# How the negated row maxima reach the queries in a two-layer hybrid attention kernel

## The chip, the cores and the metric

The kernel runs on 1 core of one Trainium2 chip. The metric is the device time of one execution in microseconds (us). Three runs of the kernel before took 954.34 to 958.46 us, median 957.71.

The engines are called by the profile's names: PE (TensorE, matmul), PEld (its weight loads), DVE (VectorE), ACT (ScalarE), POOL (GpSimd), SP (SyncE).

## The reference, cut to what matters

Two layers work on 256 context tokens and 512 latent tokens of width 1024 (fp32). Each layer mixes a gated linear attention (GLA), six heads of a latent attention (MLA) and six heads of a grouped-query attention (GQA). What the change touches is the softmax of the twelve attention heads:

```python
def attend(q, keys, vals, scale):
    s = jnp.einsum('bqhgd,bkhd->bhgqk', q, keys) * scale
    p = jax.nn.softmax(s.astype(jnp.float32), axis=-1).astype(vals.dtype)
    return jnp.einsum('bhgqk,bkhe->bqhge', p, vals)
```

A softmax subtracts each query's row maximum before the exponential. In layer 0 the 256 context queries attend to the 256 context keys, and the 512 latent queries to all 768 keys. In layer 1 only the latent queries are needed.

## The kernel before

Tokens lie in six tiles of 128 (`TILES = 6`): tiles 0 and 1 are the context, 2 to 5 the latents. `qbs(l)` lists the query blocks of a layer as (first query, number, keys): (0, 256, 256) and (256, 512, 768) in layer 0, only the second in layer 1. Every engine runs a queue written out by hand, and semaphores order the queues. `up` counts a step, `at` waits for it. PSUM has six banks that PE's work goes round: `open_` takes the next bank and waits until what lay in it six openings earlier is let go, `close` counts the step as "filled", and `let_go` names the reader that frees it.

**Maxima.** The scores are built with keys on the partitions (scores transposed), so a maximum over keys can't be taken from them. Rough scores with queries on the partitions are computed first for each tile (`maxes`, L1829, PE), and DVE reduces them (`maxima`, L1446 for a context tile, L1454 twice and then L1458 for the latent tiles). The result is `nmx[:, h % 2, :]`: 128 partitions, one column for each tile, holding the negated maxima.

**Their way to the queries.** The negated maxima enter the real scores as one more row of the contraction: the query operand (`q_hi` in MLA heads, `q_high` in GQA heads) has row 96, which holds the negated maximum of each query, and the key operand (`k_hi`, `k_low`) has ones there, written by POOL (L544, L596). For this the columns of `nmx` must become a row. In `max_rows` PE transposes each column by itself: `pe.transpose(p[0:1, ...], nmx[:, h % 2, t:t + 1], ident)`, L1838, six in layer 0 in two PSUM banks (one for each query block), four in layer 1. ACT copies each bank's row into row 96 (`neg_max`, L981) and counts `nm_row`. PE waits for `nm_row` of the query block before the block's first score unit.

**Order around it.** The loop over `heads` on PE does for head h: `project_q(h + 1)` (L1795, only while h + 1 < 6), the second last probability product of the former head (`flush(1)`, L1868), `max_rows(h)`, `project_k(h + 1)` (L1806; it does something for h = 1 and 3), the last product (`flush(0)`), and then the score units: 8 in layer 0 (two of 256 queries, six of 512), 6 in layer 1. A unit is three matmuls in MLA heads (L1915, L1916, L1917), two in GQA heads (L1921, L1923). Between the units stand the products with the values (L1868), parts of the GLA and of the modulation, and the rough scores of head h + 1. One L1868 of the source is two instructions in the trace.

ACT's queue for a head: `neg_max(h)` at the end of the former head's turn, then `head_in(h + 1)` (L902, L909: projected queries and keys out of PSUM) or `gqa_in(h + 1, 0)` (L928 and in even GQA heads L932: roundings), then one exponential for each unit (L1004), with the logarithm and exponential for the reciprocal of the former head's sums (L951, L953) behind the first. DVE's queue: `maxima(h)`, then `q_rope(h + 1)` (L1364, L1366, L1372) and `keys_rest` (L1383) in MLA heads, `normalise(h - 1)` (L1425, L1430), the GLA parts (L1335, L1339, L1345, L1351), the low parts of queries and keys, and `maxima(h + 1)`.

Of the kernel before, what the change touches and what calls it, by code (L numbers as in the profile page):

```python
# [220 lines left out]
def build(nc, tally, a, out):  # L221
    up, dma, at, let_go = tally.up, tally.dma, tally.at, tally.let_go
    with ExitStack() as ctx:
# [145 lines left out]
        def qbs(l):  # L369

            return ([(0, 256, 256)] if l < DEPTH - 1 else []) + [(256, 512, T)]
# [101 lines left out]
        def _(pool):  # L473
# [31 lines left out]
            for l in range(DEPTH):  # L505
# [36 lines left out]
                def head_ones(b):  # L542

                    pool.memset(k_hi[b][96:97, :].bitcast(F32), 1.0).then_inc(*up("kh_ones", l, b))  # L544
                    pool.wait_ge(*at("kr_rope", l))
                    pool.wait_ge(*at("act_proj", l, "small", CTX))
                    pool.wait_ge(*at("kh_ones", l, b))
                    pool.tensor_copy(k_hi[b][64:96, :], small[64:96, :]).then_inc(*up("kr_high", l, b))
                    pool.wait_ge(*at("kr_high", l, b))
                    pool.tensor_tensor(k_rest[b][64:96, :], small[64:96, :], k_hi[b][64:96, :].bitcast(F32),  # L550
                                       ALU.subtract).then_inc(*up("kr_rest", l, b))
# [40 lines left out]
                for g in range(2):  # L592
                    if g:
                        pool.wait_ge(*at("k_pad", l, 0, 1))
                    pool.memset(k_low[g][64:96, :].bitcast(F32), 0.0).then_inc(*up("k_pad", l, g, 0))
                    pool.memset(k_low[g][96:97, :].bitcast(F32), 1.0).then_inc(*up("k_pad", l, g, 1))  # L596
                pool.wait_ge(*at("k_pad", l, 1, 1))
# [36 lines left out]
        def _(act):  # L634
# [67 lines left out]
            for l in range(DEPTH):  # L702
# [273 lines left out]

                def neg_max(h):
                    for q0, nq, nk in qbs(l):
                        act.wait_ge(*at("filled", "nm", l, h, q0))
                        queries = (q_hi if h < MLA_H else q_high)[h % 2]  # L980
                        act.activation(queries[96:97, q0:q0 + nq], ps("nm", l, h, q0)[0:1, 0:nq], ACT.Copy)\  # L981
                            .then_inc(*up("nm_row", l, h, q0))
                        let_go(("nm", l, h, q0), "nm_row", l, h, q0)

                head_in(0)
# [4 lines left out]
                recips = [] if l == 0 else [(0, heads[-1], 256)]  # L990
                neg_max(0)
                for h in heads:
# [7 lines left out]
                    for j, (q0, nq, kt) in enumerate(todo):  # L1000
# [38 lines left out]
                        if j == 3 and len(qbs(l)) == 2:  # L1039
                            recip(h, *qbs(l)[0][:2])  # L1040
                    if more:
                        neg_max(h + 1)

# [12 lines left out]
        def _(dve):  # L1056
# [92 lines left out]
            for l in range(DEPTH):  # L1149
# [283 lines left out]
                def maxima(h, tile=None, former=None):  # L1433
                    if h >= 2:
                        dve.wait_ge(*at("filled", "nm", l, h - 2, 256))
                    elif l:
                        dve.wait_ge(*at("filled", "nm", l - 1, 10 + h, 256))
                    for q0, nq, nk in qbs(l):
# [19 lines left out]
                    dve.tensor_reduce(nmx[:, h % 2, 2:TILES], mxp[:, 2:TILES, :], AX, ALU.max, negate=True)\  # L1458
                        .then_inc(*up("neg_max", l, h))

                def gate_bias(l, b):
# [23 lines left out]
                queries_rest(0)  # L1485
                maxima(0)
                for h in heads:
                    if h + 1 < MLA_H:
# [19 lines left out]
                    if h + 1 < len(heads):  # L1508
                        maxima(h + 1, tile, h)
                    elif len(qbs(l)) == 2:  # L1510
                        normalise(h, *qbs(l)[0][:2])
# [42 lines left out]
        def _(pe):  # L1554
# [109 lines left out]
            for l in range(DEPTH):  # L1664
# [167 lines left out]
                def max_rows(h):  # L1832
                    pe.wait_ge(*at("neg_max", l, h))
                    for q0, nq, nk in qbs(l):
                        p = open_("nm", l, h, q0)
                        for j in range(nq // P):
                            t = q0 // P + j
                            mm = pe.transpose(p[0:1, P * j:P * j + P], nmx[:, h % 2, t:t + 1], ident)  # L1838
                        close(mm, "nm", l, h, q0)

# [45 lines left out]
                for h in heads:  # L1886
# [13 lines left out]
                    for j, (q0, nq, kt, nkt) in enumerate(units):  # L1900
# [12 lines left out]
                        if h < MLA_H:  # L1913
                            hi, rest = q_hi[h % 2], q_rest[h % 2]
                            pe.matmul(p[:, 0:nq], k_rest[h % 3][0:96, keys], hi[0:96, queries], start=True, stop=False)  # L1915
                            pe.matmul(p[:, 0:nq], k_hi[h % 3][0:97, keys], hi[0:97, queries], start=False, stop=False)  # L1916
                            mm = pe.matmul(p[:, 0:nq], k_hi[h % 3][0:96, keys], rest[0:96, queries], start=False,  # L1917
                                           stop=True)
                        else:
                            g = (h - MLA_H) // 3  # L1920
                            pe.matmul(p[:, 0:nq], k_twice[g][:, keys], q_both[h % 2][:, queries], start=True,  # L1921
                                      stop=False)
                            mm = pe.matmul(p[:, 0:nq], k_low[g][0:97, keys], q_high[h % 2][0:97, queries],  # L1923
                                           start=False, stop=True)
# [113 lines left out]
```

## Time and profile before

| | value |
|---|---|
| runs, median (lowest to highest) | 957.71 us (954.34 to 958.46) |
| profiled execution, its own time | 957.99 us |
| its span | 956.2 us |
| PE busy | 911.3 us, 4607 matmuls |
| DVE busy | 508.1 us, 893 instructions |
| ACT busy | 432.6 us, 809 instructions |
| POOL busy | 160.6 us, 193 instructions |
| attention stage of layer 0, of layer 1 | about 262 to 478 us, about 727 to 904 us |

The span is the time between the first and the last instruction that the profile shows; the profiled execution's own time is 1.8 us longer. Matmuls are pipelined: a group's duration counts from its start to the end of its pipeline, so the distance between two starts is the better measure of what one costs PE. A number in brackets behind a row is how long the engine stood idle before it, and "<-" names what ended that.

### The profile page before, as it was taken

How to read it: one execution, taken by the hardware profiler on the slowest of the kernel's cores; microseconds unless marked ns; L12 is line 12 of the kernel's file. 1: busy time of each engine (PE TensorE's matmuls, PEld its weight loads, DVE VectorE, ACT ScalarE, POOL GpSimd, SP SyncE). 2: the span in 40 equal slices, each digit the busy share in tenths (PEclk: the TensorE clock that was granted, in tenths of full speed). 3: DMA queues.
4: the chain of work that ended last, by engine and by line, in shares of the span. 5: the costliest groups of instructions: out<-in, count | busy, mean ns of one | idle time of the engine just before them, and what ended most of it. 6: DMA issues, size and time to landing. Idle time of an engine off the chain costs nothing.

```text
span 956.2 us, 12848 instructions
## 1 busy us (share of the span) xinstructions
PE 911.3 (95%) x4607; PEld 665.2 (70%) x4607; DVE 508.1 (53%) x893; ACT 432.6 (45%) x809; POOL 160.6 (17%) x193
## 2 busy tenths in 40 slices
PE   4799999999999999899999999999999999899995
PEld 3488889888666666555588887889775656445584
DVE  4455424533547676756534655553646767455524
ACT  5434434321334545666831745543324445556712
POOL 1020000001442223002162000000026311002150
PEclk9899999999999999999999999999999999999998
DMA  9740230320202222222027102321401000222022
GB/s 342 276 125 22 50 83 22 89 66 2 88 1 88 89 88 88 89 91 86 1 77 215 65 22 67 92 64 42 113 23 67 1 1 1 89 88 89 1 110 89
DMA packets 67869, 74.21 MB, mean 78 GB/s; under 512 B 6148, under 2 KB 47456, under 8 KB 67680
## 3 DMA queue, kind: packets, MB, share of 16 engines
q1 hardware_dynamic: 61392, 60.24, 19.9%
q0 software_dynamic: 4016, 12.77, 3.8%
q8 instruction: 40, 0.66, 0.3%
q10 hardware_dynamic: 2400, 0.38, 0.2%
q14 instruction: 21, 0.17, 0.1%
HBM read 69.18 MB, written 4.19 MB: 77 GB/s over the span
## 4 chain that ended last, share of the span: by engine, by line
PE 85%; DVE 6%; ACT 4%; issue 3%; POOL 1%; ACTq 1%; DVEq 0%; POOLq 0%
PE pv L1868 12%; PE bank L1640 10%; PE bank L1641 9%; PE bank L1642 9%; PE bank L1954 4%; PE bank L1956 4%; PE bank L1955 4%; PE bank L1829 4%; PE bank L1795 2%; PE bank L1921 2%; PE bank L1915 2%; PE bank L1687 2%; PE bank L1686 2%; PE bank L1688 2%; PE bank L1591 2%
## 5 line engine op out<-in xcount | busy, mean ns | idle before, releaser
L1640 PE MATMUL bank<-hA_parts,W_parts 128*128 128x512 f32 (+1 forms) x480 | 174.6, 364 | 5.1 <-DVE h_low_parts L1155 5.1
L1641 PE MATMUL bank<-hA_parts,W_parts 128*128 128x512 f32 (+1 forms) x496 | 174.5, 352 | 0.0
L1004 ACT ACTIVATE hA<-bank 128x512 f32<-128x512 f32 (+1 forms) x168 | 93.3, 562 | 89.6 <-PE bank L1917 65.3
L1454 DVE TENSOR_REDUCE mxp<-bank 128x1 f32<-128x384 f32 x192 | 96.0, 551 | 33.7 <-PE bank L1829 33.2
L1640 PEld LDWEIGHTS bank<-hA_parts,W_parts 128*128 128x128 f32 x480 | 92.4, 192 | 22.4 <-issue 10.8
L1642 PE MATMUL bank<-h_low_parts,W_parts 128*128 128x512 f32 (+1 forms) x300 | 106.0, 353 | 0.0
L1641 PEld LDWEIGHTS bank<-hA_parts,W_parts 128*128 128x128 f32 x496 | 95.4, 192 | 13.2 <-issue 1.9
L1868 PE MATMUL pv<-hA,vg 128*128 128x512 f32 (+1 forms) x168 | 81.8, 571 | 4.4 <-ACT hA L1004 4.3
L1163 DVE TENSOR_TENSOR W_parts<-W,W_parts 128x1024 fp32r<-128x1024 f32 x43 | 52.5, 1222 | 36.7 <-ACT W_parts L711 36.7
L1868 PE MATMUL pv<-hA,h_low 128*128 128x512 f32 (+1 forms) x144 | 69.3, 562 | 0.0
L711 ACT ACTIVATE W_parts<-W 128x1024 fp32r<-128x1024 f32 x43 | 45.3, 1057 | 41.2 <-DMA W<-in_w_in 40.7
L1642 PEld LDWEIGHTS bank<-h_low_parts,W_parts 128*128 128x128 f32 x300 | 57.7, 192 | 7.7
L1955 PE MATMUL bank<-W_parts,hA_parts 128*128 128x512 f32 x160 | 62.3, 389 | 0.0
L1425 DVE SCALAR_TENSOR_TENSOR hA<-pv,hA 64x512 f32<-64x512 f32 (+1 forms) x36 | 21.6, 599 | 65.4 <-ACT hA L953 65.2
L802 ACT ACTIVATE tz<-bank 128x512 f32<-128x512 f32 (+1 forms) x24 | 12.6, 526 | 84.2 <-PE bank L1642 84.2
L692 ACT ACTIVATE tz<-XA 128x1024 f32<-128x1024 f32 x16 | 16.9, 1056 | 72.9 <-DVE XA L1534 72.9
L1829 PE MATMUL bank<-W_parts 96*128 96x384 f32 (+1 forms) x108 | 44.3, 492 | 1.2 <-DVE glaqk L1326 1.0
L1211 DVE SCALAR_TENSOR_TENSOR YA<-tz,bank 128x512 f32<-128x512 f32 (+1 forms) x24 | 14.4, 598 | 57.6 <-ACT tz L802 57.6
L1529 DVE TENSOR_TENSOR rt<-bank,cqkv 128x512 f32<-128x512 f32 x20 | 13.8, 688 | 54.5 <-DMA XA<-in_x 19.4
L1868 PEld LDWEIGHTS pv<-hA,vg 128*128 128x128 f32 x168 | 29.5, 190 | 18.4 <-issue 8.0
L1642 PE MATMUL bank<-rounded,W_parts 128*128 128x512 f32 (+1 forms) x120 | 42.1, 350 | 0.0
L532 POOL TENSOR_TENSOR XA<-XA,con 128x512 f32<-128x512 f32 x10 | 12.9, 1287 | 151.6 <-DVE XA L1308 78.3
(291 smaller groups left out, 1914.3 us busy)
## 6 DMA issues: line engine op xcount, KB each, us to landing
W<-in_w_in SPq DMA_DIRECT2D x39, 512.0 KB, 4.1
W<-in_w_mod SPq DMA_DIRECT2D x8, 2048.0 KB, 8.1
W<-in_w_out SPq DMA_DIRECT2D x4, 2048.0 KB, 8.0
gqk<-in_w_mod SPq DMA_DIRECT2D x2, 1536.0 KB, 9.9
cqkv<-in_w_mod SPq DMA_DIRECT2D x2, 1536.0 KB, 14.2
XA<-in_x SPq DMA_DIRECT2D x4, 512.0 KB, 7.4
XA<-in_x POOLq DMA_DIRECT2D x4, 512.0 KB, 6.8
x_between_layers<-XA POOLq DMA_DIRECT2D x4, 512.0 KB, 3.0
```

The costliest lines, as they stand in the source:

```text
L711: act.activation(unit_parts(l, u)[0], w_units[:, 0, slot], ACT.Copy).then_inc(*up("w_high", l, u))
L1004: act.activation(prob[slot % 4][:, 0:nq], ps("sc", l, h, q0, kt)[:, 0:nq], ACT.Exp, scale=MLA_SCALE if h < MLA_H else GQA_SCALE)\
L1163: dve.tensor_tensor(rest, w_units[:, 0, slot], high.bitcast(F32), ALU.subtract)\
L1454: dve.tensor_reduce(mxp[:, t, half:half + 1], ps("mx", l, h, q0, t, half)[:, 0:384], AX, ALU.max).then_inc(*up("part_max", l, h, q0, t, half))
L1640: pe.matmul(p[:, 0:c[1]], high[:, k, :], h_hi[:, k, toks], start=(k == 0), stop=False)
L1641: pe.matmul(p[:, 0:c[1]], low[:, k, :], h_hi[:, k, toks], start=False, stop=False)
L1642: mm = pe.matmul(p[:, 0:c[1]], high[:, k, :], h_lo[k][:, toks], start=False, stop=(k == KD - 1))
L1829: close(pe.matmul(p[:, 0:n], q[:, t * P:t * P + P], k[:, n * half:n * half + n], start=True, stop=True), "mx", l, h, q0, t, half)
L1868: mm = pe.matmul(pv_banks[i % 2][:, 0:nq], v, prob[sl % 4][:, 0:nq], start=(kt == 0), stop=(kt == nkt - 1))
L1954: pe.matmul(p[:], hi, w_hi[n][k], start=(k == 0), stop=False)
L1955: pe.matmul(p[:], hi, w_lo[:, i % 2, k, :], start=False, stop=False)
L1956: mm = pe.matmul(p[:], lo, w_hi[n][k], start=False, stop=(k == KD - 1))
```

## The change

The six columns of `nmx` are transposed at once into six rows of one PSUM bank. DVE then multiplies these rows with columns of the identity: for query tile t only row t keeps its values and the other five become zero. The result goes to rows 96 to 101 of the queries, and the keys have six rows of ones there. ACT's `neg_max` is gone; a `max_rows` on DVE follows each `maxima`. DVE does the product once for each query block, two in layer 0 (256 and 512 columns) and one in layer 1 (512 columns).

```diff
-                    pool.memset(k_hi[b][96:97, :].bitcast(F32), 1.0).then_inc(*up("kh_ones", l, b))
+                    pool.memset(k_hi[b][96:96 + TILES, :].bitcast(F32), 1.0).then_inc(*up("kh_ones", l, b))
...
-                    pool.memset(k_low[g][96:97, :].bitcast(F32), 1.0).then_inc(*up("k_pad", l, g, 1))
+                    pool.memset(k_low[g][96:96 + TILES, :].bitcast(F32), 1.0).then_inc(*up("k_pad", l, g, 1))
...
-                def neg_max(h):
-                    for q0, nq, nk in qbs(l):
-                        act.wait_ge(*at("filled", "nm", l, h, q0))
-                        queries = (q_hi if h < MLA_H else q_high)[h % 2]
-                        act.activation(queries[96:97, q0:q0 + nq], ps("nm", l, h, q0)[0:1, 0:nq], ACT.Copy)\
-                            .then_inc(*up("nm_row", l, h, q0))
-                        let_go(("nm", l, h, q0), "nm_row", l, h, q0)
...
+                def max_rows(h):
+
+                    queries = (q_hi if h < MLA_H else q_high)[h % 2]
+                    dve.wait_ge(*at("filled", "nm", l, h))
+                    for q0, nq, nk in qbs(l):
+                        own = slice(q0 // P, (q0 + nq) // P)
+                        shape = [TILES, nq // P, P]
+                        dve.tensor_tensor(queries[96:96 + TILES, q0:q0 + nq].rearrange("r (t q) -> r t q", q=P),
+                                          ps("nm", l, h)[0:TILES, 0:P].unsqueeze(1).broadcast_to(shape),
+                                          ident[0:TILES, own].unsqueeze(2).broadcast_to(shape), ALU.mult)\
+                            .then_inc(*up("nm_row", l, h, q0))
+                    let_go(("nm", l, h), "nm_row", l, h, 256)
...
                     if h + 1 < len(heads):
                         maxima(h + 1, tile, h)
+                        max_rows(h + 1)
...
                 def max_rows(h):
                     pe.wait_ge(*at("neg_max", l, h))
-                    for q0, nq, nk in qbs(l):
-                        p = open_("nm", l, h, q0)
-                        for j in range(nq // P):
-                            t = q0 // P + j
-                            mm = pe.transpose(p[0:1, P * j:P * j + P], nmx[:, h % 2, t:t + 1], ident)
-                        close(mm, "nm", l, h, q0)
+                    p = open_("nm", l, h)
+                    close(pe.transpose(p[0:TILES, 0:P], nmx[:, h % 2, :], ident), "nm", l, h)
...
-                            pe.matmul(p[:, 0:nq], k_hi[h % 3][0:97, keys], hi[0:97, queries], start=False, stop=False)
+                            pe.matmul(p[:, 0:nq], k_hi[h % 3][0:96 + TILES, keys], hi[0:96 + TILES, queries], start=False, stop=False)
...
-                            mm = pe.matmul(p[:, 0:nq], k_low[g][0:97, keys], q_high[h % 2][0:97, queries],
+                            mm = pe.matmul(p[:, 0:nq], k_low[g][0:96 + TILES, keys], q_high[h % 2][0:96 + TILES, queries],
```

DVE's call for the first head, `max_rows(0)` behind `maxima(0)`, is added in the same way, and the waits in `maxima` for the transposes two heads back name the one bank.

## Rows read from the trace of the kernel before

**Rows 1.** The page, busy share of each engine and the chain that ended last.
```profile
PE 911.3 (95%) x4607; PEld 665.2 (70%) x4607; DVE 508.1 (53%) x893; ACT 432.6 (45%) x809; POOL 160.6 (17%) x193
...
PE 85%; DVE 6%; ACT 4%; issue 3%; POOL 1%; ACTq 1%; DVEq 0%; POOLq 0%
```

**Rows 2.** Waits of PE, 262 to 478 us: us in total, times, longest.
```profile
PE pv L1868 <- ACT hA L1004: 3.4, 5, 1.2
PE bank L1838 <- DVE nmx L1458: 1.9, 7, 0.3
```

**Rows 3.** Timeline, a border of layer 0: start us, us, engine, line.
```profile
376.23 0.16 DVE L1458 TENSOR_REDUCE nmx<-mxp 128x4 f32<-128x8 f32 x1
...
376.45 0.82 PE L1838 MATMUL bank<-con,nmx 128*1 128x128 f32 x6 [0.27 <-DVE nmx L1458]
376.87 1.02 ACT L981 ACTIVATE W_parts<-bank 1x256 fp32r<-1x256 f32 x2 [2.13 <-PE bank L1838]
...
377.10 1.02 PE L1868 MATMUL pv<-hA,tz 128*128 128x512 f32 x2
377.54 0.19 PEld L1915 LDWEIGHTS bank<-W_parts,hA_parts 96*128 96x128 f32 x1 [0.24 <-ACT W_parts L981]
...
380.32 0.68 DVE L1425 SCALAR_TENSOR_TENSOR hA<-pv,hA 64x512 f32<-64x512 f32 x1 [3.92 <-ACT hA L953]
```

**Rows 4.** Timeline, a border of layer 1.
```profile
814.94 0.60 PE L1838 MATMUL bank<-con,nmx 128*1 128x128 f32 x4 [0.27 <-DVE nmx L1458]
...
815.37 1.02 PE L1868 MATMUL pv<-hA,tz 128*128 128x512 f32 x2
...
816.21 0.19 PEld L1915 LDWEIGHTS bank<-W_parts,hA_parts 96*128 96x128 f32 x1 [0.64 <-ACT W_parts L981]
...
816.54 0.40 PE L1916 MATMUL bank<-W_parts 97*128 97x512 f32 x1
```

**Rows 5.** Groups by line and form, whole span: busy us, mean ns; idle before.
```profile
L1916 PEld LDWEIGHTS bank<-W_parts 97*128 97x128 f32 x84 | 16.1, 191 | 1.8 <-issue 1.7
...
L1838 PEld LDWEIGHTS bank<-con,nmx 128*1 128x1 f32 x120 | 8.9, 83 | 23.1 <-DVE nmx L1458 15.4 <-issue 5.8
...
L1364 DVE TENSOR_TENSOR rt<-bank,con 32x512 f32<-32x512 f32 x12 | 8.3, 695 | 45.7 <-ACT hA L902 45.7
...
L1921 PEld LDWEIGHTS bank<-hA_parts,wuq_parts 128*128 128x128 f32 x42 | 7.9, 188 | 6.2 <-issue 3.4 <-ACT hA_parts L981 2.6
...
L1351 DVE SCALAR_TENSOR_TENSOR YA<-bank,vth,YA 128x256 f32<-128x256 f32 x10 | 4.8, 479 | 0.2
...
L1345 DVE TENSOR_TENSOR sq<-sq,ss 128x256 f32<-128x256 f32 x10 | 4.3, 425 | 0.1
```

**Rows 6.** One line's instructions: count, duration ns min/median/max, first and last start.
```profile
L981 ACT ACTIVATE W_parts<-bank x18: 371/584/584, 266.8 to 815.6; 1x512 fp32r<-1x512 f32 x12, 1x256 fp32r<-1x256 f32 x6
...
L1335 DVE TENSOR_TENSOR sq<-sq x10: 425/1124/1253, 272.6 to 793.2; 128x256 f32<-128x256 f32 x10
...
L1425 DVE SCALAR_TENSOR_TENSOR hA<-pv,hA x36: 404/683/697, 276.9 to 904.6; 64x512 f32<-64x512 f32 x24, 64x256 f32<-64x256 f32 x12
```

**Rows 7.** Timeline, the border at 440 us, layer 0.
```profile
440.78 1.02 ACT L981 ACTIVATE hA_parts<-bank 1x256 fp32r<-1x256 f32 x2 [1.62 <-PE bank L1838]
...
443.31 0.36 ACT L1004 ACTIVATE hA<-bank 128x256 f32<-128x256 f32 x1
...
443.82 0.67 PE L1868 MATMUL pv<-hA,vg 128*128 128x256 f32 x2 [0.83 <-ACT hA L1004]
```

**Rows 8.** Timeline, GpSimd, layer 0.
```profile
369.15 0.73 POOL L595 MEMSET wuq_parts<- 32x768 f32 x1
369.94 0.73 POOL L596 MEMSET wuq_parts<- 1x768 f32 x1
```

**Rows 9.** Windows: us, each engine's busy us (instructions), PEclk, DMA share, GB/s.
```profile
441.00:455.00 14.00, 12.43 (x50) 7.56 (x49) 8.06 (x16) 11.25 (x22) 5.03 (x4) 1.00 0.01 2
...
819.00:825.00 6.00, 4.02 (x12) 2.39 (x11) 4.77 (x8) 4.05 (x8) 0.00 (x0) 0.81 0.01 1
```

More of the change, by code:

```diff
@@ L990, in _ @@
                 recips = [] if l == 0 else [(0, heads[-1], 256)]
-                neg_max(0)
                 for h in heads:
@@ L1040, in _ @@
                             recip(h, *qbs(l)[0][:2])
-                    if more:
-                        neg_max(h + 1)
                 y_high((2, 3))
@@ L1434, in maxima @@
                     if h >= 2:
-                        dve.wait_ge(*at("filled", "nm", l, h - 2, 256))
+                        dve.wait_ge(*at("filled", "nm", l, h - 2))
                     elif l:
-                        dve.wait_ge(*at("filled", "nm", l - 1, 10 + h, 256))
+                        dve.wait_ge(*at("filled", "nm", l - 1, 10 + h))
                     for q0, nq, nk in qbs(l):
@@ L1486, in _ @@
                 maxima(0)
+                max_rows(0)
                 for h in heads:
```

## The prediction

> **What bounds the kernel now.** I read the page's busy shares and its chain first. TensorE (PE) is busy 95% of the span and carries 85% of the chain that ended last, while VectorE (DVE, 53%) and ScalarE (ACT, 45%) have room on average [rows 1]. The reader is to see there that time on PE is time of the kernel. The change sits in the attention stages, some 262 to 478 us in layer 0 and 727 to 904 us in layer 1, so I read next what PE waits for in the first of them: 5 times for an exponential on ACT (3.4 us together) and 7 times for the negated maxima (1.9 us), little in 216 us [rows 2]. PE sets the pace there, with exceptions that lie at or right behind the border between two heads. Then I read one border of each layer on the timeline [rows 3, 4], because there the order in which a few instructions end decides.
>
> A border goes so: DVE ends the maxima (L1458), PE does 6 (layer 0) or 4 (layer 1) transposes (L1838), then the last probability product of the former head (L1868, two instructions), then the scores of the new head, whose first weight load (L1915) waits for the row that ACT copies (L981).
>
> **PE's own saving.** The 120 transposes become 24, one for each head and layer. In layer 0 the six start at 376.45 and the next product at 377.10: 0.65 us, 0.11 for each [rows 3]. In layer 1 the four take from 814.94 to 815.37, 0.43 us, again 0.11 [rows 4]. One transpose streams the same 128x128 identity, with six columns loaded in place of one. Loads of 1 column take 83 ns and of 128 columns 188 to 191 [rows 5], so the one transpose costs between 0.11 and 0.19; I take 0.11, as six columns are nearest to one. Saved: 0.54 us at a border of layer 0, 0.32 in layer 1.
>
> **The new way of the row.** Before, ACT starts its first copy in layer 0 at 376.87, which is 0.11 for the second transpose plus 0.31 until its reader runs. It takes 0.37 us for 256 columns [rows 6], and the load that waits for it stands at 377.54, just when PE comes to it anyway [rows 3]. After, there is one transpose, 0.31 until DVE starts, and a product over 6 partitions of 256 columns; its duration isn't in the trace. The nearest rows: 256 columns with an input in PSUM take 0.48 (L1351), with a stride-0 operand 0.42 (L1345); 512 columns with an input in PSUM and a constant table beside it take 0.69 (L1364) [rows 5]; the slowest two-input row of 256 columns is L1335's 1.25 [rows 6]. I take 0.45 and 0.69, as a PSUM input beside a table is this product's shape. Bounds: 0.40 (L1425's lower end) and 1.25 for 256 columns, 0.68 and 1.5 for 512 (0.69 plus L1335's excess of 0.8).
>
> With T the start of the first transpose, and 0.06 us from a DVE end to a PE load (L1458 ends at 376.39, the transposes stand at 376.45 [rows 3]):
> - Layer 0, a border with L1868 between: PE is free at T + 0.11 + 0.86 = T + 0.97 (two products of 0.43 each: the load behind the first stands at 377.54, 0.44 after 377.10). The row allows the load at T + 0.31 + 0.45 + 0.06 = T + 0.82 and the matmul some 0.10 later, T + 0.92. Hidden, with 0.05 to spare. All of 0.54 is gained at 11 borders: 5.9 us. The second product, of 512 columns, ends at T + 1.45; the scores that need it come after two shorter ones and over a microsecond later.
> - Layer 0, first head: nothing lies between. Before, the row was there at T + 0.42 + 0.37 + 0.06 = T + 0.85, now at T + 0.82. Nothing gained.
> - Layer 1 has only the 512-column product: matmul at T + 0.31 + 0.69 + 0.06 + 0.10 = T + 1.16, later than PE's T + 0.97. Before, its load stood 0.64 us waiting for ACT and began at 816.21, and the first score matmul ran at about T + 1.37 with T = 814.94 (816.21 to 816.54 hold the 0.10 that I give a load and the 0.23 that this matmul streamed) [rows 4]. Gained: 0.21, at 10 borders 2.1. The first head, with nothing between, gains the same 0.2 (T + 1.28 before by the same steps, T + 1.06 now) and is one of the ten. At two borders (heads 1 and 3) the key projection L1806 lies between and hides the row: 2 x 0.32 = 0.6. Layer 1: 2.7 us.
>
> **What DVE's new place in its queue costs.** The product stands behind the maxima and waits for a transpose that PE issues behind the query projection in heads 0 to 4. Queued behind it are the rotation L1364 with the keys' rests, or the normalisation L1425. Both stood idle anyway: L1364 for 45.7 us in its 12 instances until ACT's L902, which ran behind L981 [rows 5], and L1425 for 3.92 until L953 [rows 3]. L902 can now run as soon as its projection is there, and L1364 follows the products at about T + 1.5, where it came behind L981 (over at T + 1.44) and then L902. PE waits for neither, so I put this at 0; with the cover gone it would be the products' 1.1 us at a border. DVE gets 12 x (0.45 + 0.69) + 12 x 0.69 = 22 us more of work, in stretches where it stood.
>
> **What ACT gets back.** ACT loses 12 x 0.371 + 24 x 0.584 = 18.5 us [rows 6]. That is time only where PE waits for ACT. The border at 440 shows it: L981 held ACT's queue until the transposes came, two roundings (L928, L932) ran behind it, the first exponential came at 443.31, 1.5 us after L981 was over, and PE stood 0.83 us for it [rows 7]. The roundings wait for nothing late, and would now fill the 1.62 us that ACT stood before L981: the 0.83 goes, and some 0.2 of the next. Of the 3.4 us of [rows 2] the longest, 1.2, stands at the head from 394, where one rounding of the two follows L981: 0.3, and the same at the head from 455. Sum 1.5 us, an estimate (bounds 0 and 2.5).
>
> **Edits at nothing.** The memsets write six partitions in place of one: 32 and 1 take the same 0.73 us [rows 8]. The score matmuls contract 102 rows in place of 97: a load of 128 rows (L1921) takes 188 ns, one of 97 rows (L1916) 191 [rows 5]; if more rows did cost, the bound is below 0.01 us each. Layer 0 opens 12 PSUM banks fewer; a later opening then waits for an older group, never a newer one. The bank is let go at T + 1.45, as before (ACT's copies ended at T + 1.44). No DMA is moved.
>
> **Sum.** 5.9 + 2.7 + 1.5 = 10.1 us. The profiled execution took 957.99 us (span 956.2 and 1.8 around it), so 947.9; it lies 0.3 above the median of the runs, 957.71, which would give 947.6. I forecast 948.
>
> **A rule of the skill.** L1335, with both inputs in SBUF, takes 425 to 1253 ns, the long ones while GpSimd multiplies; L1425, with one input in PSUM, keeps to 404 to 697 [rows 6]. The Trainium skill (SBUF — State Buffer, section Who interferes with whom) says that a DVE instruction with at most one SBUF input does not contend with GpSimd, and that one with two does when GpSimd reads. By this rule the product (PSUM and the identity in SBUF) never takes L1335's rate and the sum stays at 10; were it treated as one with two, rival 3 would hold.
>
> **Rivals.**
> 1. The row is late: a wait takes the place of the one removed. The product takes 0.70 and 0.95. Layer 0 then has its matmul at T + 1.17 against T + 1.51 before: 0.34 x 11 = 3.7, less 0.2 at the first head. Layer 1: T + 1.42 against T + 1.37, -0.5 in all, +0.6 at the two others. With 1.0 from ACT: 4.6 gained, 953. For it: the margin of 0.05 is thin, and no row has a stride-0 operand beside a PSUM read. Against: L1364 and L1345 each show one half of it at full speed.
> 2. ACT sets the pace in the second half of layer 0, busy 11.25 of 14 us at 441 to 455 [rows 9]. If those six heads are ACT's, their 6 x 0.54 = 3.2 us are lost and the 1.5 too: 5.4 gained, 952.5; with a late row as well, 955. Against: PE waits for ACT only 3.4 us in the stage, and ACT is the engine relieved.
> 3. Slower: the product takes L1335's slow rate, 1.25 and 1.5. Place: the first score load of each head. Layer 0: T + 1.72 against T + 1.51, -0.2 x 11, and -0.8 at the first head; layer 1: T + 1.97 against T + 1.37, -0.6 x 10, and +0.6. Together -8.4: 966. It decides from a product of 1.04 us in layer 0 and 0.90 in layer 1. Against: L1425 isn't slowed.
> 4. More is gained: in layer 1 PE's granted clock was 0.81 in the mean at 819 to 825 us, with PE busy 4.02 of 6 us [rows 9]; it had stood for ACT's L928. If ACT gets there sooner, up to those 2 us come back: 946. That rounding starts from an exponential that PE releases, so I don't expect it.
>
> **Chances.** Forecast with rival 4, 945 to 950.5: 0.66. Rival 1: 0.13. Rival 2: 0.12. Rival 3: 0.05. Unseen: 0.04. About 0.5% (4.8 us, so 952.9 and 962.5) is what a measurement of this kernel can tell from no change; half of rivals 1 and 2 falls within it. Faster: 0.66 + 0.06 + 0.06 + 0.02 = 0.80; same 0.13; slower 0.07. The range takes in rivals 1 and 2 and most of the spread of single runs (954.3 to 958.5 before): 944.5 to 954.5.
>
> **What would show it.** Right: 24 transposes; L1868 0.11 us behind them; no stand of the score loads for DVE in layer 0 and one of about 0.2 us in layer 1; products of 0.45 and 0.69; no stand before L1868 in the head from 440. Wrong: a product above 0.55 us for 256 columns, PE waiting for it in layer 0, rotation or normalisation later than before, or PE waiting at the maxima (L1829) for a bank.

## The result, and the profile after

The changed kernel took 945.0 us (median of 4 runs, 943.85 to 946.4); four runs of the kernel before beside it took 954.34 to 958.46, median 956.77. The ratio is 0.987 with a 95% interval of 0.9856 to 0.9884: 11.8 us are gone, where 10.1 were forecast. The profiled execution's own time is 946.4 us and its span 944.5, where those of before were 957.99 and 956.2: 11.7 us between the two spans.

From the page after, busy shares and chain [rows 1]:

```profile
PE 900.5 (95%) x4511; PEld 657.7 (70%) x4511; DVE 530.3 (56%) x929; ACT 416.2 (44%) x773; POOL 161.1 (17%) x193
...
PE 87%; DVE 5%; ACT 3%; issue 2%; POOL 1%; ACTq 1%; DVEq 0%; POOLq 0%
```

PE has 96 matmuls fewer, DVE 36 instructions and 22.2 us more, ACT 36 instructions and 16.4 us fewer. PE still makes the time.

The transposes, their loads, and the products; each row has count, shortest, median and longest ns [rows 5, 6]:

```profile
L1839 PEld LDWEIGHTS bank<-con,nmx x24: 82/84/86, 266.1 to 881.5; 128*6 128x6 f32 x24
L1839 PE MATMUL bank<-con,nmx x24: 272/273/275, 266.5 to 881.5; 128*6 128x128 f32 x24
...
L1457 DVE TENSOR_TENSOR W_parts<-bank,con x18: 416/674/684, 266.8 to 807.0; 6x512 fp32r<-6x512 f32 x12, 6x256 fp32r<-6x256 f32 x6
```

(Another 18 products, to the other operand, show the same three times.) A load of six columns takes what one of one column took (84 ns against 83). A product takes 0.42 us (256 columns) and 0.68 (512); forecast were 0.45 and 0.69.

Timeline, a border of layer 0 after the change [rows 3]:

```profile
373.46 0.16 DVE L1447 TENSOR_REDUCE nmx<-mxp 128x4 f32<-128x8 f32 x1
373.67 0.08 PEld L1839 LDWEIGHTS bank<-con,nmx 128*6 128x6 f32 x1 [1.10 <-DVE nmx L1447]
373.67 0.27 PE L1839 MATMUL bank<-con,nmx 128*6 128x128 f32 x1 [0.28 <-DVE nmx L1447]
...
373.78 1.02 PE L1868 MATMUL pv<-hA,tz 128*128 128x512 f32 x2
373.98 1.01 DVE L1457 TENSOR_TENSOR W_parts<-bank,con 6x256 fp32r<-6x256 f32 x2 [0.37 <-PE bank L1839]
374.45 0.19 PEld L1915 LDWEIGHTS bank<-W_parts,hA_parts 96*128 96x128 f32 x1 [0.47 <-DVE W_parts L1457]
```

With T = 373.67 the probability product starts at T + 0.11, the row's product at T + 0.31, and the score load at T + 0.78, before PE is free at T + 0.97. The row is hidden.

Timeline, a border of layer 1 after the change [rows 4]:

```profile
806.67 0.27 PE L1839 MATMUL bank<-con,nmx 128*6 128x128 f32 x1 [0.28 <-DVE nmx L1447]
...
806.78 1.02 PE L1868 MATMUL pv<-hA,tz 128*128 128x512 f32 x2
806.98 0.68 DVE L1457 TENSOR_TENSOR W_parts<-bank,con 6x512 fp32r<-6x512 f32 x1 [0.37 <-PE bank L1839]
807.72 0.19 PEld L1915 LDWEIGHTS bank<-W_parts,hA_parts 96*128 96x128 f32 x1 [0.74 <-DVE W_parts L1457]
...
808.06 0.40 PE L1916 MATMUL bank<-W_parts 102*128 102x512 f32 x1
```

Here the load comes at T + 1.05, after PE is free at T + 0.97: DVE's row sets the start, as forecast.

Waits of PE after, 262 to 478 us [rows 2], all its groups:

```profile
PE pv L1868 <- ACT hA L995: 2.4, 4, 1.1
PE bank L1839 <- DVE nmx L1447: 1.9, 7, 0.3
PE bank L1833 <- ACT hA L995: 1.0, 1, 1.0
PE bank L1915 <- DVE W_parts L1457: 0.5, 1, 0.5
```

The last group is new. It is the first head, where nothing lies between the transpose and the scores: PE is through with its transposes sooner and stands for the row. Of the same view before, the two groups that are gone:

```profile
PE bank L1829 <- DVE glaqk L1326: 0.4, 1, 0.4
PE bank L1614 <- DVE cumA L1469: 0.2, 1, 0.2
```

The best map of the gain is the distance from the first transpose of one head to that of the next. I took each head's first transpose load from the two traces (12 in each layer); the differences, in us, against what the prediction had for that stretch:

```
stretch from head ..               before    after    gained   forecast
start of the span to layer 0, 0    265.99   266.10     -0.11    -
layer 0, 0                          19.49    18.87      0.62    0
layer 0, 1 to 5                    108.39   105.56      2.83    2.7
layer 0, 6, 7, 8, 9, 10             73.74    69.18      4.56    2.7 + ACT 1.5
   of these, 9                      13.99    12.49      1.50    0.54 + 0.9
layer 0, 11, to the output L1954    11.23    10.68      0.55    0.54
L1954 to layer 1                   251.64   252.92     -1.28    0
layer 1, 0                          17.00    17.02     -0.02    0.2
layer 1, 1 and 3 (L1810 between)    37.45    36.76      0.69    0.6
layer 1, 2, 4, 6 to 10              92.39    90.60      1.79    1.5
layer 1, 5                          15.62    13.79      1.83    0.2
layer 1, 11, to the end             63.26    63.02      0.24    0.2
sum                                956.20   944.50     11.70   10.1
```

Two lines hold something of the clock's, which I keep apart from the change. In the profile after, PE's granted clock fell to 0.50 (1.2 GHz) between the layers; the profile before has no fall there. Columns as in rows 9:

```profile
583.00:584.00 1.00, 1.00 (x4) 0.61 (x4) 1.00 (x3) 0.97 (x2) 0.00 (x0) 0.93 0.00 0
584.00:585.00 1.00, 1.00 (x4) 0.81 (x3) 0.68 (x2) 1.00 (x2) 0.00 (x0) 0.50 0.00 0
```

PE counts as busy there, but just before the fall it ran eight small matmuls in 2.8 us, from 580.53 on:

```profile
580.53 2.84 PE L1709 MATMUL bank<-small,wa 32*128 32x256 f32 x8
```

The profile before runs the same eight in the same 2.84 us, at 588.95 (L1705 there), without a fall behind them. It has its fall in layer 1 instead [rows 9], in the stretch of head 5, which lasted 15.62 us there and 13.99 in a later profile with the same code in layer 1 (layer0_only, below) and no fall: 1.63 us. Between the layers a later profile without a fall took 1.31 less than the one after (262.29 against 263.60, rounding_early). Apart from both falls the change gained 11.70 - 1.63 + 1.31 = 11.4 us: 8.6 in layer 0 (forecast 7.4) and 2.9 in layer 1 (forecast 2.7). That the falls aren't the change's is argued: the one in layer 1 is there in three profiles of kernels with the whole change (product twice, third product, wait later, all below) and missing in three others (after, and both with ACT held); the one between the layers stands in every profile with the change but the three with the roundings earlier, so that the change makes it more likely isn't ruled out.

### The profile page after: what moved, and what is told of

Read it like the earlier page. It is cut to its first block, busy times and chain, and to the rows that moved or that the text cites. A ratio compares the mean times of both kernels' runs of the same rounds, so it can differ in the third digit from the quotient of the medians.

```text
span 944.5 us, 12656 instructions
## 1 busy us (share of the span) xinstructions
PE 900.5 (95%) x4511; PEld 657.7 (70%) x4511; DVE 530.3 (56%) x929; ACT 416.2 (44%) x773; POOL 161.1 (17%) x193
## 4 chain that ended last, share of the span: by engine, by line
PE 87%; DVE 5%; ACT 3%; issue 2%; POOL 1%; ACTq 1%; DVEq 0%; POOLq 0%
PE pv L1868 12%; PE bank L1644 10%; PE bank L1646 10%; PE bank L1645 10%; PE bank L1956 4%; PE bank L1954 4%; PE bank L1955 4%; PE bank L1833 4%; PE bank L1799 2%; PE bank L1921 2%; PE bank L1915 2%; PE bank L1691 2%; PE bank L1690 2%; PE bank L1692 2%; PE bank L1595 2%
```

## Experiments

Each was timed beside the kernel before. "Stretch" is the distance used in the table above, read from each profile.

**More transposes.** The changed kernel with PE's transposes put back to six and four for each head, each of six columns.

```diff
+                    for j in range(sum(nq // P for _, nq, _ in qbs(l)) - 1):
+                        pe.transpose(p[0:TILES, 128 * (1 + j % 3):128 * (2 + j % 3)], nmx[:, h % 2, :], ident)
```

> The changed kernel with 5 (layer 0) or 3 (layer 1) more transposes a head in front of the one that counts, written to columns of the same bank that nothing reads. ACT's relief and DVE's product stay. Theory P (the gain is PE's own time, 0.107 us for each transpose taken out): 96 x 0.107 = 10.3 us come back, ratio to before 0.997 to 1.000, some 954 to 956 us. Rival Q (most of the gain comes from the queues: ACT freed of the row copy): only a few us come back, 946 to 949.

Measured: 957.6 us, ratio 0.9996 (0.9982 to 1.0009). The whole gain is gone. In layer 0 the stretches of heads 1 to 5 are back at 108.42 us, 0.57 more for each than after the change, those of heads 6 to 10 at 71.89, 0.54 more for each. In layer 1 the ten stretches without head 5 take 147.27, 0.4 more than before the change: DVE's product takes 0.68 us where ACT's copy took 0.58 [rows 6], both behind four transposes. So the gain hangs on the transposes that PE is spared. What ACT gets back without them is 73.74 - 71.89 = 1.85 us, all of it in heads 6 to 10.

**Rows on DVE.** The kernel before, with ACT's copy as a DVE copy in the place where the change has its product.

```diff
-                        act.activation(queries[96:97, q0:q0 + nq], ps("nm", l, h, q0)[0:1, 0:nq], ACT.Copy)\
+                        dve.tensor_copy(queries[96:97, q0:q0 + nq], ps("nm", l, h, q0)[0:1, 0:nq])\
```

> The kernel before with one thing moved: the row copies out of PSUM are done by DVE (one partition, no mask) where the product stands in the changed kernel; the 120 transposes, one row of the queries, 97 rows of contraction stay. P: PE's work is unchanged; ACT's relief gives 2.5 to 3 us, the slower copy (0.68 against 0.58 us) takes back 0.1 us at ten borders of layer 1: 1.5 to 3 us gained, ratio about 0.998. Q: most of the 11.8 us gained, ratio about 0.99.

Measured: 956.73 us, ratio 0.9996 (0.9981 to 1.001). The median shows nothing of the 1.5 to 3 us that were expected, and its interval reaches only to 1.8. The span was 952.7, but 2.2 of its 3.5 us lie ahead of the first transpose (263.8 against 266.0 us), where the granted clock was higher (0.70 against 0.50 at 31 to 35 us, 1.00 against 0.60 at 88 to 92). The stretches say more: heads 6 to 10 of layer 0 gain 1.87, as in the run before, the ten of layer 1 lose 0.43, every other stretch is as before. The copies in its trace:

```profile
L1455 DVE CAST W_parts<-bank x18: 418/683/684, 264.7 to 811.7; 1x512 fp32r<-1x512 f32 x12, 1x256 fp32r<-1x256 f32 x6
```

So a copy of one row from PSUM takes DVE what the masked product of six rows takes (418 and 683 against 416 and 674 to 684): mask and broadcast cost nothing here, and moving the row to DVE by itself is worth about 1.4 us, too little for the medians to tell.

**Product twice.** The change, with every product made twice in turn, the second counted as the row.

```diff
+                        for twice_ in range(2):
+                            if twice_:
+                                dve.wait_ge(*at("nm_first", l, h, q0))
+                            dve.tensor_tensor(queries[96:96 + TILES, q0:q0 + nq] ...
+                                .then_inc(*up("nm_row" if twice_ else "nm_first", l, h, q0))
```

> The changed kernel with DVE's masked product done twice in a row, the second behind the first. It asks where the row is on the path. P: row ready 0.03 to 0.2 us before PE in layer 0 and after it in layer 1: doubled, it costs 0.3 us at nine borders of layer 0, 0.45 at its first head and the whole 0.7 at ten borders of layer 1, in all 10 to 11 us, ratio about 0.998. Rival S (the row is hidden in both layers): under 3 us, ratio below 0.990.

Measured: 956.68 us, ratio 1.0003 (0.9991 to 1.0014): a row later by one product costs all of the gain, a little more than expected. The border in its timeline:

```profile
372.62 0.27 PE L1842 MATMUL bank<-con,nmx 128*6 128x128 f32 x1 [0.27 <-DVE nmx L1447]
...
372.93 2.18 DVE L1460 TENSOR_TENSOR W_parts<-bank,con 6x256 fp32r<-6x256 f32 x4 [0.37 <-PE bank L1842]
373.85 0.19 PEld L1918 LDWEIGHTS bank<-W_parts,hA_parts 96*128 96x128 f32 x1 [0.93 <-DVE W_parts L1460]
```

The load stands at T + 1.23, 0.45 later than after the change, where PE was free at T + 0.97. In layer 0 this costs 0.36 to 0.39 us in each of eight heads, so the row had some 0.08 to spare; it costs 0.61 in head 0 and nothing in heads 1 and 3, where the key projection lies between. In layer 1 the ten stretches lose 5.2 us: 0.7 in each of seven, 0.2 in head 0, nothing in heads 1 and 3. There the row has nothing to spare.

**Layer 0 only.** The change in layer 0, the old way in layer 1 (the memsets write six rows in both).

> The change in layer 0 only; layer 1 keeps four transposes, ACT's copy and 97 rows. By the steps between the transposes of neighbouring heads, layer 0's share of the gain is 8.6 us and layer 1's 2.9 without the clock's falls. P: 8.6 gained, ratio 0.991, some 948.5. Rival (the gain is spread by something common to both layers, or layer 1 carries more, as the profiles with their clock falls read, 4.5): ratio above 0.992.

Measured: 949.24 us beside 956.57, ratio 0.9927 (0.991 to 0.9945), 7.3 us gained where 8.6 were expected. The ratio by itself lies in the rival's range (above 0.992), and its interval takes in the expected 0.991, so the medians don't decide. The stretches do: layer 0 is the changed kernel's (193.64 us for heads 0 to 10, there 193.61) and layer 1 the old one's (146.85 for the ten, there 146.84). The two layers' gains are independent.

**ACT held.** The changed kernel, in which ACT still waits for each head's transpose and then copies columns of a constant table to a spare row that nothing reads (three times 256 columns in layer 0, 1.31 us; two in layer 1). This puts ACT's queue back to about where it was, and no one waits for the copies. (The row is short because memory is: a first form with a spare row of 512 columns needed 2048 B for each partition where 1328 were left, and so has no time.)

```diff
+                def held(h):
+                    act.wait_ge(*at("filled", "nm", l, h))
+                    for q0, nq, nk in qbs(l):
+                        for part in range(nq // 256):
...
+                            act.activation(spare[0:1, 0:256], con[0:1, 0:256], ACT.Copy).then_inc(*up("held", l, h, q0, part))
```

> The changed kernel in which ACT still waits for the transpose at each border and then makes copies of about the former length (one partition, pieces of 256 columns) into a tile that nothing reads. P: the part of the gain that comes from ACT's queue comes back, by the steps between heads 0.22, 0.43, 0.96 and 0.25 at four borders of layer 0 and up to 0.5 at its first head: 2 to 2.5 us, ratio 0.989 to 0.990. Rival (the queues are worth nothing once PE is shorter): 0.987.

Measured: 953.58 us, ratio 0.9961 (0.9948 to 0.9974): 7.6 us of span are back, three times the 2 to 2.5 expected. Waits of PE, 262 to 480 us:

```profile
PE pv L1882 <- ACT hA L1007: 5.3, 7, 1.4
PE bank L1853 <- DVE nmx L1461: 1.9, 7, 0.3
PE bank L1847 <- ACT hA L1007: 1.0, 1, 1.0
PE bank L1626 <- ACT cumA L664: 1.0, 2, 0.5
PE bank L1632 <- DVE cumA L1485: 0.7, 2, 0.4
```

The hold was too long by 0.3 us against the 1.02 that L981 took [rows 3], so I repeated it shorter.

**ACT held, shorter.** As before, with one copy of 256 and one of 328 columns in layer 0: 0.92 us, a little less than L981.

```diff
-                        for part in range(nq // 256):
+                        for part in range(1):
...
+                            act.activation(spare[0:1, 0:min(nq, 328)], con[0:1, 0:min(nq, 328)], ACT.Copy) ...
```

> As the kernel with ACT held (three copies of 256 columns, 1.31 us in layer 0, where the row copies took 1.02), but with one copy of 256 and one of 328 columns, about 0.95 us. Theory T (in layer 0 ACT's chain and PE's chain were nearly tied at the even borders and the GQA heads, so that each edit alone gains little and the two together gain most): 5 us and more still come back, ratio 0.992 to 0.995, and the distances at borders 6 to 10 stay within 0.2 of 14.3, 15.9, 15.8, 13.7, 13.1. Rival U (what came back with 1.31 us was the 0.3 us that the hold was too long): 2 to 3 us come back, 0.989 to 0.990.

Measured: 949.94 us, ratio 0.9914 (0.99 to 0.9929), 3.8 us of span back, between the two theories: theory T wanted 5 us and more, rival U 2 to 3. Heads 1 to 5 of layer 0 keep their whole gain (105.54 us, after 105.56), layer 1 too (144.41 against 144.38). What is back lies in head 0 (19.55, the 19.49 of before) and in heads 6 to 10: 72.28, so of 4.56 only 1.46 stays. Four of these five stretches came as theory T had them, that of head 8 0.4 shorter (15.43 against 15.8). Its waits of PE:

```profile
PE pv L1882 <- ACT hA L1007: 4.2, 7, 1.2
PE bank L1853 <- DVE nmx L1461: 1.9, 7, 0.3
PE bank L1847 <- ACT hA L1007: 1.0, 1, 1.0
PE bank L1929 <- DVE W_parts L1471: 0.5, 1, 0.5
PE bank L1847 <- DVE glaqk L1329: 0.4, 1, 0.4
```

and the head that begins at 437 us in it:

```profile
437.11 0.92 ACT L986 ACTIVATE spare<-con 1x256 f32<-1x256 f32 x2 [1.51 <-PE bank L1853]
...
437.94 0.83 ACT L930 ACTIVATE hA_parts<-gqk 64x768 fp32r<-64x768 f32 x1
...
438.67 0.82 ACT L934 ACTIVATE rounded<-gqk 128x768 fp32r<-128x768 f32 x1
439.40 0.36 ACT L1007 ACTIVATE hA<-bank 128x256 f32<-128x256 f32 x1
...
439.90 0.46 PE L1882 MATMUL pv<-hA,vg 128*128 128x256 f32 x1 [1.00 <-ACT hA L1007]
```

This is the border of rows 7 again, with a stand of 1.00 in place of 0.83: PE has saved its transposes and gives them back to ACT. How far ACT decides is seen from when a head's first exponential starts behind its first transpose, in us, and from the stretch that goes with it:

```
                            first exponential        stretch of head
                            6, 8, 10    7, 9         6      7      8      9      10
before                      2.2         2.95         14.46  16.24  15.81  13.99  13.25
rows on DVE                 1.95        1.95         14.24  15.81  15.81  13.03  13.00
ACT held (1.31 us)          2.40        3.00         14.64  16.28  15.81  14.03  13.44
ACT held, shorter (0.92)    2.01        2.61         14.28  15.88  15.43  13.65  13.05
after                       1.41        1.41         13.69  15.27  15.27  12.49  12.47
```

Between the two holds, exponential and stretch move together, by 0.39 us each in every head (0.36 to 0.40). In these runs ACT's chain (hold, roundings, first exponential) sets the stretch. But neither hold ends where L981 ended, which was 1.44 us behind the first transpose: the long one ends 0.18 later, the short one 0.20 earlier, as it is shorter and starts behind one transpose instead of two. So the 1.46 that the short hold leaves of the gain is for the most part ACT's time and not PE's. An estimate for a hold that puts the exponential back to its old place (2.2 and 2.95), read between the two runs: 14.46, 16.23, 15.63, 13.98 and 13.25, which is 0.2 us in all below the kernel before. No run has exactly this hold.

In heads 6 to 10, then, relieving ACT alone is worth 1.85, PE alone some 0.2 by this estimate and no more than 1.46, both 4.56. Before the change ACT's chain was the longer one in heads 6, 7, 9 and 10 (by 0.22, 0.43, 0.96 and 0.25, the gains of rows on DVE), PE's in head 8. In head 0 either alone is worth nothing and both 0.62.

**Three edits past the change.** The waits that were left pointed at three things, and each was tried: PE standing for the maxima at each border (0.28 in the timelines above), one stand of 2.0 us for a rounding (L928) in the last MLA head of layer 1, and the row itself in layer 1.

*A third product kept back.* PE keeps three probability products back behind a head's last unit, from head 4 on, so that one more lies in front of the maxima.

```diff
-                        flush(2)
+                        flush(3 if 4 <= h < heads[-1] and j + 1 == len(units) else 2)
```

> The changed kernel in which PE, in the last score unit of heads 4 to 10, leaves three products with the values outstanding instead of two, so that two of them stand between the last rough scores and the transpose. P: the 0.44 us that PE stands there for the negated maxima (DVE needs 1.3 us behind the last rough scores, one product covers 0.86) goes at 14 borders: 6.2 us, ratio 0.980 to 0.982, some 939. Rival (the exponentials or the banks of the next head come late instead): within 1.5 us of the changed kernel.

Measured: 939.63 us, ratio 0.9825 (0.9809 to 0.9841), 5.4 us below the changed kernel where 6.2 were expected. In layer 0 heads 4, 5 and 7 to 10 gain 0.4 to 0.9 each, and head 6 loses 0.1.

*Roundings earlier.* ACT makes the first two of the four roundings for head 6 at the top of head 5's turn, where they came behind its first two exponentials; DVE's copy `k_twice` for the first group moves ahead of the normalisation.

```diff
+                        else:
+                            gqa_in(h + 1, 0)
+                            gqa_in(h + 1, 1)
...
-                        if h + 1 == MLA_H and j < 4:
+                        if h + 1 == MLA_H and 2 <= j < 4:
...
+                    if h + 1 == MLA_H:
+                        twofold_keys(0)
```

> The changed kernel in which ACT does the first two parts of the first GQA head's roundings (L922, L928, in layer 1 L932) ahead of the exponentials of head 5, where the row copy used to hold its queue, and DVE writes its half of those keys ahead of the normalisation. P: the wait of 1.98 us in layer 1 goes, and the clock's fall of 1.6 us that three of four profiles show behind it, and about 1.0 in layer 0: 2.5 to 4 us, ratio about 0.984. Rival (the exponentials of head 5 come late by the same amount): no change, 0.987.

Measured: 941.52 us, ratio 0.9846 (0.9831 to 0.9861), as expected: head 5 goes from 16.86 to 15.50 us in layer 0 and from 13.79 to 11.73 in layer 1. No other head moves.

*Both.*

> Both edits together, at different places of PE's order. P: the sum, 8 to 10 us below the changed kernel, ratio 0.977 to 0.979, 935 to 937. Rival: they share the same stand at the border into head 6 and add up to 1 us less.

Measured: 935.79 us, ratio 0.9787 (0.9772 to 0.9802). They add up: 5.4 and 3.5 us below the changed kernel's 945.0 alone, 9.2 together.

*The wait one matmul later.* The MLA score unit's first matmul (L1915) doesn't read rows 96 to 101; the wait for the row goes behind it. Same edit for the two of a GQA unit. On top of both:

```diff
                         if kt == 0:
-                            pe.wait_ge(*at("nm_row", l, h, q0))
...
                             pe.matmul(p[:, 0:nq], k_rest[h % 3][0:96, keys], hi[0:96, queries], start=True, stop=False)
+                            if kt == 0:
+                                pe.wait_ge(*at("nm_row", l, h, q0))
```

> The kernel with both edits (third product, roundings early), and PE's wait for the row moved behind the first matmul of a head's first score unit, which reads rows 0 to 95 (or the 128 rows of the other operand) and not the row. P: in layer 1 the row comes 0.1 us after PE at nine or ten borders and 0.2 us at the first head; this goes: 1.0 to 1.3 us, ratio about 0.9775, 934.6. In layer 0 nothing but 0.1 at its first head. Rival (the row was hidden): no change, 0.9787.

Measured: 933.93 us beside 957.65, ratio 0.9759 (0.9745 to 0.9772), the fastest of all. The stretches of layer 1 sum to 1.44 us less than with both alone. Its border:

```profile
800.04 0.27 PE L1848 MATMUL bank<-con,nmx 128*6 128x128 f32 x1
...
800.15 1.02 PE L1877 MATMUL pv<-hA,tz 128*128 128x512 f32 x2
800.35 0.68 DVE L1464 TENSOR_TENSOR W_parts<-bank,con 6x512 fp32r<-6x512 f32 x1 [0.80 <-PE bank L1848]
800.58 0.19 PEld L1923 LDWEIGHTS bank<-W_parts,hA_parts 96*128 96x128 f32 x1 [0.24 <-issue]
...
801.09 0.19 PEld L1926 LDWEIGHTS bank<-W_parts 102*128 102x128 f32 x1 [0.31 <-DVE W_parts L1464]
```

The transposes no longer stand for the maxima, the first score load follows at T + 0.54, and only the second (L1926) waits for the row, to T + 1.05 as before.

*The same edit on the changed kernel alone.*

> The changed kernel with that one edit alone. P: 1.0 to 1.3 us below it, 944 against 945, ratio about 0.986; the distance between the transposes of neighbouring heads of layer 1 falls from 17.02, 17.03, 11.86, 13.87 by 0.1 each. Rival: the distances stay.

Measured: 945.22 us beside 957.65, ratio 0.9873 (0.9856 to 0.989), no different from the change. The median misses the 1.0 to 1.3 us that were expected. Its stretches have them: the ten of layer 1 fall by 1.27 us, though not by 0.1 each but by 0.16 to 0.23 in seven of them and by nothing in heads 0, 1 and 3. Its one profile has a clock fall in head 5 there (15.16 us against 13.79), and a gain of 1.3 is no larger than such a fall, so it can hide it in the median.

## Why the prediction came out as it did

The mechanism was right for PE's own time and for the row, and the sign with it; the sum was 1.3 us short of the 11.4 that the change gained apart from the clock. What failed is the step that put DVE's new place in its queue at 0 and, with it, the size of what ACT gets back: these fell short by 0.62 us in the first head of layer 0 and by 0.43 in the head from 408. The median lies further off, 945.0 against 948, and for 1.4 us of that the change does nothing: the profiled execution is the slowest of the four (946.4). That 945.0 still touches the range of the forecast with rival 4 (945 to 950.5) is luck, as that rival's cause didn't happen. Step by step:

- **PE's own saving.** 0.54 at a border of layer 0: right in size, but in heads 6 to 10 only together with ACT's relief (below). Heads 1 to 5 gained 0.57 each and head 11 gained 0.55; the one transpose, which I had left open between 0.11 and 0.19 us, costs 0.11 (373.67 to 373.78).
- **The new way of the row.** Products of 0.42 and 0.68 against 0.45 and 0.69; the stride-0 operand beside a PSUM read costs nothing here (rows on DVE). The margin in layer 0, "0.05 to spare", was 0.08. So rival 1 (late row, 953) was near: a product 0.1 us longer would have begun it, and the product made twice shows where it leads, 956.7. Rival 3 (966) falls with the product's longest time, 684 ns.
- **Layer 1.** "Gained: 0.21" at a border: nine gained 0.25 in the mean (0.20 to 0.45), the two with the projection 0.35 (forecast 0.32). That the first head "gains the same 0.2" failed. PE came 0.2 earlier and stood for GpSimd instead, 6.0 us into the head in both traces; before, and then after:

```profile
736.50 1.14 PE L1759 MATMUL bank<-XA 64*128 64x256 f32 x8 [0.55 <-POOL XA L525]
```

```profile
729.35 1.14 PE L1763 MATMUL bank<-XA 64*128 64x256 f32 x8 [0.80 <-POOL XA L525]
```

- **Layer 0, first head.** "Nothing gained" failed: 0.62. I had priced only the way of the row, which was indeed a tie. But DVE no longer waits for ACT's L902 behind L981 before it rotates: the rotation that stood at 268.77 us starts at 267.88, all that DVE does behind it follows, and the mask L1326, for which PE stood 0.40, is there in time.

```profile
276.47 0.41 PE L1829 MATMUL bank<-W_parts 96*128 96x384 f32 x1 [0.40 <-DVE glaqk L1326]
```

  The step that failed is "PE waits for neither, so I put this at 0": I looked for a loss there and did not ask for a gain. That group stood in the view of waits that I read, and I passed over it. Each hold on ACT brings the stand back (0.4, and the stretch is 19.5 again). In the run with the rows on DVE alone it stays, and in the one with more transposes it is gone and the stretch still takes 19.48: there the load that waits for the row stands 1.75 us behind the first transpose load, where it stood at 1.27 before and 1.21 after. The rest of the 0.62 can be followed from load to load. 0.06 is the row itself. Another 0.2 is there by the first unit of the second block (the load L1915 stands 4.31 behind the first transpose load before, and 4.01 after, as a stand of 0.16 ahead of it is gone; what ended that stand the trace doesn't name). The mask brings it to 0.6.
- **What ACT gets back.** 1.5 forecast (0.9 in the head from 440, 0.3 in each of two others); 1.85 measured with PE's saving taken out, and 1.86 beyond 0.54 a head in the change itself. The head from 440 was right: the 0.83 is gone, the first exponential comes 1.41 us behind the transposes where it came 2.94 behind, and the stretch gained 1.50. Heads 6 and 10 got 0.2 each where 0.3 was forecast. Missed was the head from 408, 0.97 gained against 0.54. There the gate bias hung on ACT: L953, the normalisation, DVE's L1469, then PE's L1614 all come earlier, and this wait is gone; before:

```profile
415.19 1.10 PE L1614 MATMUL bank<-cumA,con 128*128 128x512 f32 x2 [0.17 <-DVE cumA L1469]
```

- **Rival 2** (ACT sets the pace in six heads, 952.5) did not happen, yet its premise was nearly true of the kernel before: in four of the heads ACT's chain was the longer one, and where ACT keeps the time it had, nearly all of PE's saving in heads 6 to 10 is lost (953.58 us with the long hold, 949.94 with the short one). The evidence named against it ("ACT is the engine relieved") was what decided. The sum "5.9 + 2.7 + 1.5" reads as if its terms were independent; the first is paid in full only because the third is.
- **Rival 4** (the clock behind the stand for L928) happened in the numbers and not by its cause: the stand is 1.98 us long after the change as well, and the clock stayed up behind it. Falls of the same size turn up elsewhere, which takes the gain back in one profile and gives it in the next. I take this for the spread of executions, about 1.5 us for a fall; the kernel before alone spreads from 954.3 to 958.5 us, with a mean granted clock of 0.996 at the one end and 0.989 at the other.
- **The rule of the Trainium skill** (SBUF — State Buffer, section Who interferes with whom: a DVE instruction with one SBUF input does not contend with GpSimd) held. In the kernel after, the product at 724.04 us lay for 0.39 us beside a GpSimd subtraction of two SBUF operands (L550, 722.63 to 724.43) and took 684 ns, where its like took 682 to 684. With the third product kept back the overlap is 0.47 us, and the time is the same:

```profile
853.58 1.26 POOL L607 TENSOR_TENSOR W_parts<-W,glav_parts 128x512 fp32r<-128x512 f32 x1 [39.04 <-ACT glav_parts L969]
854.37 0.68 DVE L1457 TENSOR_TENSOR hA_parts<-bank,con 6x512 fp32r<-6x512 f32 x1 [0.68 <-PE bank L1839]
```

## What to carry to other kernels

When work moves off an engine, list everything behind it in its queue, and for each item who waits for it in the view of waits, down to the entries of 0.2 us; two of the misses here were such entries, and the third a stand that took the place of a gain. Where two engines' chains are nearly as long as each other, price the relief of both together: here ACT's alone was worth 1.85, PE's alone some 0.2 (at most 1.46), both 4.56. When an edit stands in for time that was taken away, compare where it ends and not only how long it is: 0.2 us of difference in five heads was most of the 1.46. And compare by the distance between the same instruction of neighbouring loop turns: it showed steps of 0.2 us, where the interval of such a median is 1.3 us either way.

## What was not expected of the hardware

- In the profile after, the granted clock fell to 0.50 (1.2 GHz) between 584 and 587 us, right behind eight matmuls of 32 rows; five profiles (before, rows on DVE, roundings earlier, both, wait one later) run the same eight without a fall. A fall in layer 1 appeared behind the 2 us stand for L928 in six profiles (before, more transposes, rows on DVE, product twice, third product, wait later on the changed kernel) and not in four others with the same stand (after, layer 0 only, both with ACT held). Each cost 1.3 to 1.6 us. A third place is the first 93 us: there three profiles have fewer and shorter falls (rows on DVE, product twice, third product) and reach the first transpose at 263.6 to 263.8 us, and the others at 265.6 to 266.3. The Trainium skill (TensorE: Matmul & The Clock Gate, section What's actually happening) says that the gate follows how busy PE has recently been. That fits the falls behind the stand. For the one between the layers the traces can't tell, as PE counts as busy there, and why the same work goes without a fall in other executions they don't show.
- From the transposes to the first instruction that reads them it is 0.31 us, on ACT and on DVE alike (376.45 + 0.11 to 376.87 for ACT's second transpose [rows 3]; 373.67 to 373.98 for DVE).
- DVE takes 0.68 us for 512 columns from PSUM with 1 partition or 6, as a copy or as a product with a broadcast table; the 18.5 us that ACT had for this became 21.3 on DVE.
- A score load of 102 rows takes 189 ns, one of 97 took 191.
